# A hybrid encoder layer on eight cores: the gates' chain in float32, and the MLP's rectifier moved to ScalarE with another order of work

## Chip, cores and metric
One Trainium2 chip, all eight cores. Every core runs the same program on its own 128 of the 1024 tokens; there is no traffic between cores. The metric is the device time in microseconds (us) of the slowest core. The engines are TensorE (PE; its weight loads PEld), VectorE (DVE), ScalarE (ACT), GpSimd (POOL) and SyncE (SP), which issues the loads.

## What is computed
One layer over x (1, 1024, 1024) and 256 memory tokens, all float32, cut from the reference:

```python
h = x
h = h + parallel_mixer(rmsnorm(h, norm_mix_g), w_in, gla_w_gate, gla_b_gate, ...)
h = h + cross_attention(rmsnorm(h, norm_x_g), rmsnorm(mem, norm_mem_g), xa_w_q, xa_w_kv, xa_w_o)
h = h + jnp.square(jax.nn.relu(rmsnorm(h, norm_ffn_g) @ ffn_w1)) @ ffn_w2      # 1024 -> 4096 -> 1024
return rmsnorm(h, final_norm_g)

# in the mixer, the gated linear attention's decays:
log_a = jax.nn.log_sigmoid(g_lr @ w_gate + b_gate) / 16      # g_lr: (S, 16), w_gate: (16, 256)
```

The mixer is chunk-causal with a state carried forward: a token's state is the sum over all earlier tokens of their decayed keys times values.

## The kernel before
**Numbers.** Products are made in float32r, in three parts: every operand is split into a high part (`_hi`, written by ScalarE as a float32r copy) and a low part (`_lo`, what is left, written by VectorE), and TensorE does hi x hi, hi x lo and lo x hi (`three`, lines 1439 to 1441). In the profile the low part of weights is called `w_raw_lo`.

**Weights.** All large weights come as units of 128 x 2048 float32 (1 MB). For each unit SyncE issues the load (`load_unit`), ScalarE makes the high part (`split_to`), VectorE the low part (`lo_to`), and TensorE does 12 matmuls of 128x512. Rings of up to 13 raw and 8 high slots hold them; the order of units is fixed, and each engine's queue is written out by hand, with semaphores between queues. An instruction that waits holds all that stands behind it on its engine.

**Key stage** (the first 105 us). A core needs the state of all tokens before its own, so it goes over up to eight tiles n = 0 to 7 of 128 tokens. Per tile TensorE does `keys(n)` (48 matmuls of 272 or 256 columns), and inside them the gates of the tile before: `turn_glr` (transpose the low-rank gate input), `gates` (times `wg`), and `exponents` (running sums of the log gates `la`, a product with a triangular table and one with ones for the sums of whole tiles, `la_sum`). ScalarE makes `glr`, the log-sigmoid's logarithm (`gate_ln`), the exponentials (`key_decay`), the row norms of the next tile (`row_norm`, which gives `rstd`), tile copies (`xt_hi_of`) and a weight unit. VectorE makes `glr_t` (`glr_t_of`), `la` (`log_gate`), the decayed keys (`decayed_keys`, with the factors `kdr`), the low parts of tiles (`xt_lo_of`) and of a unit. `gates` and the table's part of `exponents` are float32r: `la` is split in `la_hi` and `la_lo`, and the gate product stacks three copies of 32 rows (`GATE_ROWS` = 96), so that one matmul does the three parts. The product with ones is float32. The stage ends with `turned_keys`, products of the decayed keys with the tokens' rows.

**Middle** (105 to 258.9 us): states, scores, mixer output, cross-attention.

**MLP** (from 258.9 us). Eight blocks b of 512 hidden columns. `up(b)` uses two units, `down(b)` two. TensorE's order is up 0 and 1, `turn_hidden(0)`, and then for each b: `up(b + 2)`, first half of `down(b)`, `turn_hidden(b + 1)`, second half of `down(b)`. A hidden block goes: `up` in PSUM, rectifier times the row's scale (`relu_of`, VectorE), square (`square_of`, ScalarE), transpose (`turn_hidden`), high part (`hid_hi_of`, ScalarE), low part (`hid_lo_of`, VectorE). Between these the two engines split units: VectorE's loop has, in the first turn, four units, relu 2, one unit, `hid_lo(1)`, and in each later turn three units, relu b + 1, one unit, `hid_lo(b)`.

Of the kernel before, what the change touches and what calls it, by code (L numbers as in the profile page):

```python
# [16 lines left out]
ALU = mybir.AluOpType  # L17
# [152 lines left out]
def build(nc, xt_in, xr_in, x_in, mem_in, w_in, wk_in, wg_in, consts_in, rope_in, gains_in, gfin_in, out):  # L170
    with ExitStack() as ctx:
# [33 lines left out]
        with ExitStack() as sums:  # L205
            later = sb("later", [P, P], F32R, sums)
# [42 lines left out]
        with ExitStack() as r3:  # L249
            tables = sb("tables", [P, NCONST - C_TABLES], F32, r3)  # L250
            rope_t = sb("rope_t", [P, TILES, 2, DK // 2], F32, r3)
            la_own = sb("la_own", [P, GK_COLS], F32, r3)
            la_hi = sb("la_hi", [P, 2, GK_COLS], F32R, r3)
            la_lo = sb("la_lo", [P, 2, GK_COLS], F32R, r3)
            wg_raw, wg = split_in_place("wg_raw", [P, GK_COLS], r3)
            glr = sb("glr", [P, 2, 3, QUADRANT], F32, r3)
            glr_t = sb("glr_t", [P, 2, P], F32R, r3)
            ln_t = sb("ln_t", [P, 2, GK_COLS], F32, r3)
            la = sb("la", [P, GK_COLS], F32, r3)
            la_sum = sb("la_sum", [P, 2, GK_COLS], F32, r3)  # L260
            ee = sb("ee", [P, 2, GK_COLS], F32, r3)
            k2 = sb("k2", [P, 2, 512], F32, r3)
            rot_a = sb("rot_a", [P, 256], F32, r3)
            rot_b = sb("rot_b", [P, 256], F32, r3)
            kdr = sb("kdr", [P, HEADS + 1], F32, r3)
# [60 lines left out]
        la_lo_ready = sem("la_lo_ready")  # L326
# [161 lines left out]
        def la_parts(n):  # L488

            return la_hi[:, n % 2, :], la_lo[:, n % 2, :]  # L490
# [31 lines left out]
        def _(sp):  # L522
# [35 lines left out]
            sp.dma_start(wg_raw[0:GATE_ROWS, :], wg_in).then_inc(wg_loaded, 16)  # L558
# [33 lines left out]
        @block.gpsimd  # L592
        def _(pool):
            G = nc.gpsimd
            chain = Chain(pool, pool_chain)
            G.memset(ones[:, :], 1.0).then_inc(fills, 1)

            G.memset(glr[:, :, :, :], 1.0).then_inc(fills, 1)

            pool.wait_ge(t_done, KT)  # L600
            G.memset(at[:, :, :], 0.0).then_inc(at_zeroed, 1)
            pool.wait_ge(mem_loaded, 16)
            G.tensor_tensor(yc[:, :], mem_raw[:, :, :].rearrange("p k n -> p (k n)"),
                            mem_raw[:, :, :].rearrange("p k n -> p (k n)"), ALU.mult).then_inc(mem_sq_ready, 1)
            pool.wait_ge(mem_sq_ready, 1)

            for n in (4 * N_MEM, 2 * N_MEM):
                chain.done(G.tensor_tensor(yc[:, 0:n], yc[:, 0:n], yc[:, n:2 * n], ALU.add))
            G.tensor_tensor(yc[:, 0:N_MEM], yc[:, 0:N_MEM], yc[:, N_MEM:2 * N_MEM], ALU.add).then_inc(mem_sum_ready, 1)

        @block.scalar
        def _(act):
# [52 lines left out]
            def glr_of(n):  # L665
                act.wait_ge(k_done, n + 1)
                act.wait_ge(rstd_ready, n + 1)
                if n > 1:
                    act.wait_ge(glr_turned, n - 1)
                else:  # L670
                    act.wait_ge(fills, 2)
                copy(glr[:, n % 2, :, 0:RANK], ps[:, n % 3, GK_COLS:KEY_A].unsqueeze(1).broadcast_to([P, 3, RANK]),
                     rstd[:, n:n + 1]).then_inc(glr_ready, 1)
# [38 lines left out]
            def row_norm(n):  # L712

                act.wait_ge(xr_loaded[n - 1], 16)
                chain.done(A.activation(gate[:, :], xr_raw[:, n - 1, :], ACT.Square, accum_out=stat[:, 16 + n:17 + n]))
                rsqrt(rstd[:, n:n + 1], stat[:, 16 + n:17 + n], D).then_inc(rstd_ready, 1)
# [234 lines left out]
            def square_of(b):  # L951
                act.wait_ge(relu_ready, b + 1)
                act_slot = yc[:, D + (b % 2) * 512:D + (b % 2 + 1) * 512]
                A.activation(act_slot, act_slot, ACT.Square).then_inc(hid_ready, 1)
# [8 lines left out]
            square_of(0)  # L963
            split_to(U_FF + 7)
            square_of(1)
            split_to(U_FF + 8)
            hid_hi_of(0)
            for b in range(1, NBLK):
                split_to(min(U_FF + 4 * b + 8, UNITS))
                if b + 1 < NBLK:  # L970
                    square_of(b + 1)
                split_to(min(U_FF + 4 * b + 9, UNITS))
                hid_hi_of(b)
# [13 lines left out]
        def _(dve):  # L987
# [53 lines left out]
            def log_gate(n):  # L1041

                dve.wait_ge(ln_ready, n + 1)

                dst = (la_own[:, :], la_sum[:, 1, :])[n] if n < 2 else la[:, :]
                V.scalar_tensor_tensor(dst, ps[:, GATE_BANK, 0:GK_COLS], 0.0, ln_t[:, n % 2, :], ALU.min, ALU.subtract)\
                    .then_inc(la_ready, 1)
                if n == 0:
                    return
                dve.wait_ge(la_ready, n + 1)  # L1050

                if n > 2:
                    dve.wait_ge(e_done, n - 1)
                hi, lo = la_parts(n)
                chain.done(V.tensor_copy(hi, dst))
                V.tensor_tensor(lo, dst, hi.bitcast(F32), ALU.subtract).then_inc(la_lo_ready, 1)
                if 1 < n < TILES - 1:
                    if n > 2:
                        dve.wait_ge(la_sum_ready, n - 2)
                    V.tensor_tensor(la_sum[:, n % 2, :], la_sum[:, (n - 1) % 2, :], dst, ALU.add).then_inc(la_sum_ready, 1)  # L1060

            def gate_weights():

                high, low = slice(0, 2 * QUADRANT), slice(2 * QUADRANT, GATE_ROWS)

                high_parts = glr_t[low, :, :].rearrange("p a b -> p (a b)")
                V.tensor_copy(wg[high, :], wg_raw[high, :])
                chain.done(V.tensor_copy(high_parts, wg_raw[low, :]))
                chain.done(V.tensor_tensor(wg[low, :], wg_raw[low, :], high_parts.bitcast(F32), ALU.subtract))

            def glr_t_of(n):

                dve.wait_ge(glr_turned, n + 1)
                if n > 1:
                    dve.wait_ge(z_done, n - 1)
                low = slice(QUADRANT, 2 * QUADRANT)
                chain.done(V.tensor_copy(glr_t[0:GATE_ROWS, n % 2, :], ps[0:GATE_ROWS, GATE_BANK, 0:P]))
                V.tensor_tensor(glr_t[low, n % 2, :], ps[low, GATE_BANK, 0:P], glr_t[low, n % 2, :].bitcast(F32), ALU.subtract)\
                    .then_inc(glr_t_ready, 1)
# [14 lines left out]
            def decayed_keys(n):  # L1094
# [10 lines left out]
                if n > 2:  # L1105
# [3 lines left out]
                V.tensor_scalar(kdr[:, 0:HEADS], consts[:, C_KDEC + n * HEADS:C_KDEC + (n + 1) * HEADS], r, r, ALU.mult, ALU.mult)  # L1109
                V.tensor_scalar(kdr[:, HEADS:HEADS + 1], r, r, None, ALU.mult)  # L1110
                rotate(dst[:, 256:512], ps[:, 3 + bank, 0:GK_COLS], n, rot_a[:, :], rot_b[:, :])
                V.tensor_tensor(heads(dst[:, 256:512]), heads(dst[:, 256:512]),
                                kdr[:, 0:HEADS].unsqueeze(2).broadcast_to([P, HEADS, DK]), ALU.mult)
                dve.wait_ge(ee_ready, n)
                V.scalar_tensor_tensor(dst[:, 0:256], ps[:, bank, 0:256], kdr[:, HEADS:HEADS + 1], ee[:, n % 2, :], ALU.mult, ALU.mult)\
# [272 lines left out]
            dve.wait_ge(rx_ready, 2)  # L1388

            def relu_of(b):  # L1390
                dve.wait_ge(up_done, b + 1)

                if b > 1:
                    dve.wait_ge(hid_turned, b - 1)
                V.tensor_scalar(yc[:, D + (b % 2) * 512:D + (b % 2 + 1) * 512], ps[:, b % 2, :], stat[:, 10:11], 0.0,  # L1395
                                ALU.mult, ALU.max).then_inc(relu_ready, 1)

# [33 lines left out]
        def _(pe):  # L1431
# [36 lines left out]
            def turn_glr(n):  # L1468
# [524 lines left out]
```

## Time and profile before

| | |
|---|---|
| time, median of 3 runs | 363.22 us (362.2 to 363.35) |
| profiled execution | 363.57 us; span of its slowest core 361.7 us (cores 359.5 to 361.7) |
| TensorE busy | 334.2 us (92%), 1864 matmuls |
| VectorE busy | 266.2 us (74%) |
| ScalarE busy | 224.2 us (62%) |
| loads | 79.42 MB, mean 220 GB/s |
| chain that ended last | PE 78%, DVE 7%, DMA 5%, ACT 4% |

The span is from the first to the last instruction of a core. Busy times are sums over instructions; TensorE's matmuls overlap, so its busy time is not time at its peak. In a row, "<-" ahead of a name says what ended the idle time of the instruction; "issue" means that the profile shows no releaser. A row's line is that of kernel.py; L618 is ScalarE's copy helper, L1012 VectorE's low part of a unit.

### The profile page before, as it was taken

To read this page: it belongs to the slowest core of one execution; us is meant where nothing else is said; L and a number is where in the kernel's file an instruction comes from. 1 tells how busy PE (TensorE), PEld (TensorE's weight loads), DVE (VectorE), ACT (ScalarE), POOL (GpSimd) and SP (SyncE) were. 2 spreads that over 40 slices of the span, in tenths; PEclk is the share of its full clock that TensorE was granted. 3 is DMA by queue.
4 is the path that set the end of the run, shared out by engine and by line. 5 is a ranking of instruction groups with operands and counts; after the bars stand their busy time and mean duration, and the time that the engine had idled before them with its cause. 6 is when DMAs were issued, how large, how long until landed. Compare 5 with 4: busy or idle time off the path is not lost.

```text
span 361.7 us, 4840 instructions; the slowest of 8 cores (359.5 to 361.7 us)
## 1 busy us (share of the span) xinstructions
PE 334.2 (92%) x1864; PEld 283.6 (78%) x1864; DVE 266.2 (74%) x342; ACT 224.2 (62%) x314; POOL 9.7 (3%) x11
## 2 busy tenths in 40 slices
PE   1698779999999999999999999999999999999893
PEld 1598778997788888887998888887777778888672
DVE  1554499889869973746689749596869999999913
ACT  3574967676278634345578286757679578877502
POOL 0000000000000016200000000000000000000000
PEclk9999999999999999999999999999999999999998
DMA  7999967336730002326799968967999999999201
GB/s 150 312 310 255 307 232 232 118 118 178 287 118 0 1 14 103 119 115 232 248 275 308 334 232 248 322 244 206 312 336 342 328 342 337 335 338 347 90 2 58
DMA packets 13526, 79.42 MB, mean 220 GB/s; under 512 B 1632, under 2 KB 1856, under 8 KB 5440
## 3 DMA queue, kind: packets, MB, share of 16 engines
q1 hardware_dynamic: 13360, 79.10, 66.7%
q8 instruction: 15, 0.25, 0.3%
q14 instruction: 7, 0.06, 0.1%
q10 hardware_dynamic: 144, 0.02, 0.0%
HBM read 78.59 MB, written 0.52 MB: 219 GB/s over the span
## 4 chain that ended last, share of the span: by engine, by line
PE 78%; DVE 7%; DMA 5%; ACT 4%; SPq 3%; issue 3%; ACTq 0%; DVEq 0%
PE ps L1439 24%; PE ps L1441 23%; PE ps L1440 23%; DMA xt_raw<-xt_in 5%; DVE w_raw_lo L1012 5%; PE ps L1597 3%; SPq L553 1%; ACT w_hi L618 1%; PE ps L1654 1%; PE ps L1658 1%; ACT a_hi L618 1%; PE ps L1493 1%; PE ps L1632 1%; DVE own_x_lo L1032 1%; DVE yc L1395 1%
## 5 line engine op out<-in xcount | busy, mean ns | idle before, releaser
L1012 DVE TENSOR_TENSOR w_raw_lo<-w_raw,w_hi 128x2048 fp32r<-128x2048 f32 x61 | 137.8, 2284 | 13.2 <-ACT w_hi L618 13.2
L618 ACT ACTIVATE w_hi<-w_raw 128x2048 fp32r<-128x2048 f32 x62 | 116.2, 1907 | 8.2 <-DMA w_raw<-w_in 8.2
L1439 PE MATMUL ps<-w_hi,a_hi 128*128 128x512 f32 (+1 forms) x232 | 92.7, 399 | 14.3 <-DVE w_raw_lo L1123 11.0
L1440 PE MATMUL ps<-w_raw_lo,a_hi 128*128 128x512 f32 (+1 forms) x232 | 90.5, 390 | 0.0
L1439 PEld LDWEIGHTS ps<-w_hi,a_hi 128*128 128x128 f32 x232 | 44.6, 192 | 26.0 <-issue 12.2
L1441 PE MATMUL ps<-w_hi,own_x_lo 128*128 128x512 f32 (+2 forms) x136 | 52.9, 389 | 0.0
L1440 PEld LDWEIGHTS ps<-w_raw_lo,a_hi 128*128 128x128 f32 x232 | 44.8, 193 | 8.1
L1441 PE MATMUL ps<-w_hi,a_lo 128*128 128x512 f32 x96 | 37.7, 393 | 0.0
L1439 PE MATMUL ps<-w_hi,xt_hi 128*128 128x272 f32 x112 | 33.3, 297 | 4.1 <-issue 3.0
L1440 PE MATMUL ps<-w_raw_lo,xt_hi 128*128 128x272 f32 x112 | 31.9, 285 | 0.0
L1441 PE MATMUL ps<-w_hi,xt_raw_lo 128*128 128x272 f32 x112 | 31.9, 285 | 0.0
L1441 PEld LDWEIGHTS ps<-w_hi,own_x_lo 128*128 128x128 f32 x136 | 26.7, 196 | 5.3
L1439 PEld LDWEIGHTS ps<-w_hi,xt_hi 128*128 128x128 f32 x112 | 21.3, 191 | 5.2 <-issue 5.2
L1439 PE MATMUL ps<-k_hi,xf_hi 128*128 128x512 f32 x56 | 22.5, 401 | 1.1 <-issue 1.1
L1441 PE MATMUL ps<-k_hi,xr_raw_lo 128*128 128x512 f32 x56 | 21.9, 390 | 0.0
L1440 PE MATMUL ps<-k_lo,xf_hi 128*128 128x512 f32 x56 | 21.8, 389 | 0.0
L1440 PEld LDWEIGHTS ps<-w_raw_lo,xt_hi 128*128 128x128 f32 x112 | 21.3, 190 | 0.1
L1441 PEld LDWEIGHTS ps<-w_hi,a_lo 128*128 128x128 f32 x96 | 18.0, 188 | 4.2
L1441 PEld LDWEIGHTS ps<-w_hi,xt_raw_lo 128*128 128x128 f32 x112 | 21.2, 189 | 0.0
L1439 PE MATMUL ps<-mem_hi,w_hi 128*128 128x256 f32 x64 | 18.5, 288 | 0.0
L1441 PE MATMUL ps<-mem_hi,w_raw_lo 128*128 128x256 f32 x64 | 18.0, 281 | 0.0
L1440 PE MATMUL ps<-mem_raw_lo,w_hi 128*128 128x256 f32 x64 | 18.0, 281 | 0.0
(219 smaller groups left out, 530.9 us busy)
## 6 DMA issues: line engine op xcount, KB each, us to landing
w_raw<-w_in SPq DMA_DIRECT2D x62, 1024.0 KB, 12.2
xt_raw<-xt_in SPq DMA_DIRECT2D x7, 512.0 KB, 9.0
xr_raw<-xr_in SPq DMA_DIRECT2D x7, 512.0 KB, 12.3
w_raw<-wk_in SPq DMA_DIRECT2D x3, 528.0 KB, 12.8
mem_raw<-mem_in SPq DMA_DIRECT2D x1, 1024.0 KB, 5.1
w_raw<-wk_in SPq DMA_DIRECT2D x2, 264.0 KB, 6.7
own_x<-xt_in SPq DMA_DIRECT2D x2, 256.0 KB, 5.6
h<-x_in SPq DMA_DIRECT2D x1, 512.0 KB, 11.8
```

The costliest lines, as they stand in the source:

```text
L553: sp.dma_start(w_raw[:, lo * KEY_COLS:hi * KEY_COLS], wk_in[:, lo * KEY_COLS:hi * KEY_COLS]).then_inc(wk_loaded[i], 16)
L618: return A.activation(dst, src, ACT.Copy, scale=scale)
L1012: V.tensor_tensor(lo_of(u), raw_of(u), hi_of(u).bitcast(F32), ALU.subtract).then_inc(w_lo_ready, 1)
L1032: last = V.scalar_tensor_tensor(a0_lo[:, c], own_x[:, c], gains[:, G_MIX + kt:G_MIX + kt + 1], a0_hi[:, c].bitcast(F32), ALU.mult, ALU.sub ...
L1395: V.tensor_scalar(yc[:, D + (b % 2) * 512:D + (b % 2 + 1) * 512], ps[:, b % 2, :], stat[:, 10:11], 0.0, ALU.mult, ALU.max).then_inc(relu_r ...
L1439: T.matmul(dst, a_hi, b_hi, start=start, stop=False)
L1440: T.matmul(dst, a_hi, b_lo, start=False, stop=False)
L1441: return T.matmul(dst, a_lo, b_hi, start=False, stop=stop)
L1493: last = T.matmul(dst, ones[:, :], la_sum[:, (n - 1) % 2, :], start=False, stop=True)
L1597: last = T.transpose(ps[:, bank, (col + b) * P:(col + b + 1) * P], src[:, b * P:(b + 1) * P], ident)
L1632: last = T.matmul(ps[:, bank, b * 2 * DV:(b + 1) * 2 * DV], src[0:CHUNK, b * P:(b + 1) * P], v_own[0:CHUNK, c:c + 2 * DV], start=True, sto ...
L1654: T.matmul(ps[:, bank, c], at[:, g * HEADS + hd, :], v_own[:, g * 512 + hd * DV:g * 512 + (hd + 1) * DV], start=True, stop=False, skip_gro ...
```

## The change
In the gates' chain: the low-rank input is copied once (32 columns instead of 3 x 32), transposed, and taken to SBUF by one VectorE copy; `gates` is one float32 matmul of 32 rows; `exponents` multiplies the float32 table with the float32 `la`, without the split, and waits for `la` itself. The sum of tiles (`gate_sum`) stands after it. `kdr` is made by ScalarE in `row_norm` for all tiles ahead. `later`, `la_hi`, `la_lo` and `gate_weights` go, and `wg_in` has 32 rows instead of 96. In the MLP: rectifier and square stand together on ScalarE (`hidden_of`), the rectifier as an activation Relu with the scale, and both engines' orders change: `hid_hi(b)` and `hid_lo(b)` come before hidden b + 1 and earlier among the units. TensorE's order stays.

```diff
-GATE_ROWS = 3 * QUADRANT
+GATE_ROWS = 32
...
-                copy(glr[:, n % 2, :, 0:RANK], ps[:, n % 3, GK_COLS:KEY_A].unsqueeze(1).broadcast_to([P, 3, RANK]),
-                     rstd[:, n:n + 1]).then_inc(glr_ready, 1)
+                copy(glr[:, n % 2, 0:RANK], ps[:, n % 3, GK_COLS:KEY_A], rstd[:, n:n + 1]).then_inc(glr_ready, 1)
...
             def row_norm(n):
-                rsqrt(rstd[:, n:n + 1], stat[:, 16 + n:17 + n], D).then_inc(rstd_ready, 1)
+                chain.done(rsqrt(rstd[:, n:n + 1], stat[:, 16 + n:17 + n], D))
+                squared = kdr[:, n, HEADS:HEADS + 1]
+                chain.done(A.activation(squared, rstd[:, n:n + 1], ACT.Square))
+                copy(kdr[:, n, 0:HEADS], consts[:, C_KDEC + n * HEADS:C_KDEC + (n + 1) * HEADS], squared).then_inc(rstd_ready, 1)
...
-            def square_of(b):
+            def hidden_of(b):
+                act.wait_ge(up_done, b + 1)
+                act.wait_ge(rx_ready, 2)
+
+                if b > 1:
+                    act.wait_ge(hid_turned, b - 1)
+                act_slot = yc[:, D + (b % 2) * 512:D + (b % 2 + 1) * 512]
+                A.activation(act_slot, ps[:, b % 2, :], ACT.Relu, scale=stat[:, 10:11]).then_inc(relu_ready, 1)
                 act.wait_ge(relu_ready, b + 1)
-                act_slot = yc[:, D + (b % 2) * 512:D + (b % 2 + 1) * 512]
                 A.activation(act_slot, act_slot, ACT.Square).then_inc(hid_ready, 1)
...
-            square_of(0)
+            hidden_of(0)
             split_to(U_FF + 7)
-            square_of(1)
+            hidden_of(1)
             split_to(U_FF + 8)
             hid_hi_of(0)
             for b in range(1, NBLK):
-                split_to(min(U_FF + 4 * b + 8, UNITS))
+                split_to(min(U_FF + 4 * b + 7, UNITS))
+                hid_hi_of(b)
+                split_to(min(U_FF + 4 * b + 9, UNITS))
                 if b + 1 < NBLK:
-                    square_of(b + 1)
-                split_to(min(U_FF + 4 * b + 9, UNITS))
-                hid_hi_of(b)
+                    hidden_of(b + 1)
...
-                dst = (la_own[:, :], la_sum[:, 1, :])[n] if n < 2 else la[:, :]
-                V.scalar_tensor_tensor(dst, ps[:, GATE_BANK, 0:GK_COLS], 0.0, ln_t[:, n % 2, :], ALU.min, ALU.subtract)\
-                    .then_inc(la_ready, 1)
...
-                hi, lo = la_parts(n)
-                chain.done(V.tensor_copy(hi, dst))
-                V.tensor_tensor(lo, dst, hi.bitcast(F32), ALU.subtract).then_inc(la_lo_ready, 1)
+                if n > 3:
+                    dve.wait_ge(e_done, n - 2)
+                V.scalar_tensor_tensor(la_of(n) if n else la_own[:, :], ps[:, GATE_BANK, 0:GK_COLS], 0.0, ln_t[:, n % 2, :],
+                                       ALU.min, ALU.subtract).then_inc(la_ready, 1)
+
+            def gate_sum(n):
+
+                dve.wait_ge(la_ready, n + 1)
+                if n > 2:
+                    dve.wait_ge(e_done, n - 1)
+                    dve.wait_ge(la_sum_ready, n - 2)
+                V.tensor_tensor(la_sum[:, n % 2, :], la_sum[:, (n - 1) % 2, :], la_of(n), ALU.add).then_inc(la_sum_ready, 1)
...
-                chain.done(V.tensor_copy(glr_t[0:GATE_ROWS, n % 2, :], ps[0:GATE_ROWS, GATE_BANK, 0:P]))
-                V.tensor_tensor(glr_t[low, n % 2, :], ps[low, GATE_BANK, 0:P], glr_t[low, n % 2, :].bitcast(F32), ALU.subtract)\
-                    .then_inc(glr_t_ready, 1)
+                V.tensor_copy(glr_t[0:GATE_ROWS, n % 2, :], ps[0:GATE_ROWS, GATE_BANK, 0:P]).then_inc(glr_t_ready, 1)
...
-                V.tensor_scalar(kdr[:, 0:HEADS], consts[:, C_KDEC + n * HEADS:C_KDEC + (n + 1) * HEADS], r, r, ALU.mult, ALU.mult)
-                V.tensor_scalar(kdr[:, HEADS:HEADS + 1], r, r, None, ALU.mult)
...
-            relu_of(0)
-            lo_to(U_FF + 5)
-            relu_of(1)
             lo_to(U_FF + 7)
             hid_lo_of(0)
             for b in range(1, NBLK):
+                lo_to(min(U_FF + 4 * b + 6, UNITS))
+                hid_lo_of(b)
                 lo_to(min(U_FF + 4 * b + 7, UNITS))
-                if b + 1 < NBLK:
-                    relu_of(b + 1)
-                lo_to(min(U_FF + 4 * b + 8, UNITS))
-                hid_lo_of(b)
...
-                pe.wait_ge(la_lo_ready, n)
+                if n == 1:
+                    pe.wait_ge(tables_loaded, 32)
+                pe.wait_ge(la_ready, n + 1)
                 dst = ps[:, GATE_BANK, 0:GK_COLS]
-                hi, lo = la_parts(n)
-                T.matmul(dst, later[:, :], hi, start=True, stop=False)
-                last = T.matmul(dst, later[:, :], lo, start=False, stop=n == 1)
+                last = T.matmul(dst, mixer_table(C_SUF, P), la_of(n), start=True, stop=n == 1)
...
-        "wg_in": np.ascontiguousarray(np.tile(gate_rows, (3, 1))),
+        "wg_in": np.ascontiguousarray(gate_rows),
```

## Rows read from the trace of the kernel before

**Rows 1.** Stretches: length, busy PE, PEld, DVE, ACT, POOL, clock, DMA, GB/s
```profile
9.00:34.40 25.40, 20.72 (x144) 19.61 (x144) 13.02 (x23) 15.25 (x31) 0.00 (x0) 1.00 0.97 292
...
57.10:86.80 29.70, 28.85 (x198) 26.61 (x199) 27.13 (x53) 21.28 (x39) 0.00 (x0) 1.00 0.39 133
...
105.00:258.90 153.90, 153.67 (x897) 130.55 (x896) 110.93 (x135) 92.64 (x136) 9.11 (x5) 1.00 0.58 188
...
290.30:344.10 53.80, 52.32 (x236) 42.42 (x237) 50.56 (x30) 39.01 (x29) 0.00 (x0) 1.00 0.86 295
```

**Rows 2.** Timeline of TensorE: start, duration, instruction, [idle before <-releaser]
```profile
43.44 0.36 PE L1439 MATMUL ps<-w_hi,xt_hi 128*128 128x272 f32 x1 [2.25 <-issue]
...
46.16 0.38 PE L1488 MATMUL ps<-la_hi,later 128*128 128x256 f32 x1 [1.02 <-DVE la_lo L1056]
...
51.31 0.39 PE L1480 MATMUL ps<-wg_raw_lo,glr_t 96*128 96x256 f32 x1 [1.18 <-DVE glr_t L1078]
...
57.14 0.37 PE L1439 MATMUL ps<-w_hi,xt_hi 128*128 128x272 f32 x1 [0.53 <-issue]
...
86.81 0.47 PE L1439 MATMUL ps<-k_hi,xf_hi 128*128 128x512 f32 x1 [0.82 <-issue]
...
93.81 0.47 PE L1439 MATMUL ps<-k_hi,xf_hi 128*128 128x512 f32 x1 [0.26 <-issue]
...
290.28 0.47 PE L1439 MATMUL ps<-w_hi,a_hi 128*128 128x512 f32 x1 [1.36 <-ACT a_hi L618]
...
344.11 0.47 PE L1439 MATMUL ps<-w_hi,a_hi 128*128 128x512 f32 x1 [1.50 <-issue]
```

**Rows 3.** Chain that ended last: start, time occupied, TensorE instructions
```profile
55.94 0.12 PE ps L1488
...
56.18 0.43 PE ps L1493 x2
...
103.83 0.43 PE ps L1552 x2
```

**Rows 4.** Key stage, groups by line: xcount, busy us, mean ns, idle
```profile
L1055 DVE CAST la_hi<-la 128x256 fp32r<-128x256 f32 x6 | 1.8, 294 | 0.2
...
L1056 DVE TENSOR_TENSOR la_lo<-la,la_hi 128x256 fp32r<-128x256 f32 x6 | 2.6, 426 | 0.2
...
L1078 DVE TENSOR_TENSOR glr_t<-ps,glr_t 32x128 fp32r<-32x128 f32 x8 | 2.3, 284 | 0.3
...
L1109 DVE TENSOR_SCALAR kdr<-consts,rstd 128x4 f32<-128x4 f32 x7 | 2.0, 284 | 0.0
```

**Rows 5.** Timelines of ScalarE and VectorE in the key stage
```profile
43.48 0.20 ACT L637 ACTIVATE rstd<-rstd 128x1 f32<-128x1 f32 x1
...
55.82 1.22 DVE L1039 TENSOR_TENSOR xt_raw_lo<-xt_raw,xt_hi 128x1024 fp32r<-128x1024 f32 x1
...
85.63 1.08 DVE L501 TENSOR_TENSOR xr_raw_lo<-xr_raw,xf_hi 128x896 fp32r<-128x896 f32 x1
```

**Rows 6.** Groups by line: rectifier, nearest ScalarE form, table load
```profile
L1395 DVE TENSOR_SCALAR yc<-ps,stat 128x512 f32<-128x512 f32 x8 | 6.0, 745 | 2.8 <-PE ps L1441 2.8
...
L618 ACT ACTIVATE mv_hi<-ps,stat 128x512 fp32r<-128x512 f32 x4 | 2.7, 684 | 8.8 <-PE ps L1441 8.8
...
L639 ACT ACT_TABLE_LOAD x1 | 1.3, 1283 | 0.7 <-PEq L1986 0.7
```

**Rows 7.** Timelines of VectorE and ScalarE around the first MLP stall
```profile
285.77 0.74 DVE L1395 TENSOR_SCALAR yc<-ps,stat 128x512 f32<-128x512 f32 x1
...
286.54 0.63 ACT L954 ACTIVATE yc<-yc 128x512 f32<-128x512 f32 x1 [4.33 <-DVE yc L1395]
...
289.49 0.69 DVE L1401 TENSOR_TENSOR a_lo<-ps,a_hi 128x512 fp32r<-128x512 f32 x1 [0.78 <-ACT a_hi L618]
...
289.36 5.51 ACT L618 ACTIVATE w_hi<-w_raw 128x2048 fp32r<-128x2048 f32 x3
...
290.10 6.68 DVE L1012 TENSOR_TENSOR w_raw_lo<-w_raw,w_hi 128x2048 fp32r<-128x2048 f32 x3
```

More of the change, by code:

```diff
@@ L143 @@
 XF_SLOTS = 3
-QUADRANT = 32
-GATE_ROWS = 3 * QUADRANT
+GATE_ROWS = 32
 KEY_LOADS = ((0, 1), (1, 2), (2, 4), (4, 6), (6, 8))
@@ L203, in build @@
         dec = sb("dec", [P, 2])
-        with ExitStack() as sums:
-            later = sb("later", [P, P], F32R, sums)
         rm_all = sb("rm_all", [P, N_MEM])
@@ L252, in build @@
             la_own = sb("la_own", [P, GK_COLS], F32, r3)
[L253 to L257, printed above, removed]
+            wg = sb("wg", [P, GK_COLS], F32, r3)
+            glr = sb("glr", [P, 2, GATE_ROWS], F32, r3)
+            glr_t = sb("glr_t", [P, 2, P], F32, r3)
             ln_t = sb("ln_t", [P, 2, GK_COLS], F32, r3)
-            la = sb("la", [P, GK_COLS], F32, r3)
+            la = sb("la", [P, 2, GK_COLS], F32, r3)
             la_sum = sb("la_sum", [P, 2, GK_COLS], F32, r3)
@@ L264, in build @@
             rot_b = sb("rot_b", [P, 256], F32, r3)
-            kdr = sb("kdr", [P, HEADS + 1], F32, r3)
+            kdr = sb("kdr", [P, TILES, HEADS + 1], F32, r3)
         with ExitStack() as r3:
@@ L325, in build @@
         la_ready = sem("la_ready")
-        la_lo_ready = sem("la_lo_ready")
         la_sum_ready = sem("la_sum_ready")
@@ L486, in xt_slot, with la_of @@
             return xt_raw[:, s, :], xt_hi[:, s, :], xt_lo[:, s, :]
-        def la_parts(n):
-            return la_hi[:, n % 2, :], la_lo[:, n % 2, :]
+        def la_of(n):
+            return la_sum[:, 1, :] if n == 1 else la[:, n % 2, :]
         def split_xf_lo(waiter, engine, f):
@@ L557, in _ @@
             sp.dma_start(consts[:, :], consts_in[:, 0:C_TABLES]).then_inc(consts_loaded, 16)
-            sp.dma_start(wg_raw[0:GATE_ROWS, :], wg_in).then_inc(wg_loaded, 16)
+            sp.dma_start(wg[0:GATE_ROWS, :], wg_in).then_inc(wg_loaded, 16)
             load_xt(2)
@@ L596, in _ @@
             G.memset(ones[:, :], 1.0).then_inc(fills, 1)
-            G.memset(glr[:, :, :, :], 1.0).then_inc(fills, 1)
+            G.memset(glr[:, :, :], 1.0).then_inc(fills, 1)
             pool.wait_ge(t_done, KT)
@@ L1043, in log_gate @@
                 dve.wait_ge(ln_ready, n + 1)
-                dst = (la_own[:, :], la_sum[:, 1, :])[n] if n < 2 else la[:, :]
-                V.scalar_tensor_tensor(dst, ps[:, GATE_BANK, 0:GK_COLS], 0.0, ln_t[:, n % 2, :], ALU.min, ALU.subtract)\
-                    .then_inc(la_ready, 1)
-                if n == 0:
-                    return
+                if n > 3:
[3 more added lines that the diff above has]
+            def gate_sum(n):
                 dve.wait_ge(la_ready, n + 1)
@@ L1053, in log_gate @@
                     dve.wait_ge(e_done, n - 1)
-                hi, lo = la_parts(n)
-                chain.done(V.tensor_copy(hi, dst))
-                V.tensor_tensor(lo, dst, hi.bitcast(F32), ALU.subtract).then_inc(la_lo_ready, 1)
[L1057 to L1069, printed above, removed]
+                    dve.wait_ge(la_sum_ready, n - 2)
+                V.tensor_tensor(la_sum[:, n % 2, :], la_sum[:, (n - 1) % 2, :], la_of(n), ALU.add).then_inc(la_sum_ready, 1)
             def glr_t_of(n):
@@ L1075, in glr_t_of @@
                     dve.wait_ge(z_done, n - 1)
-                low = slice(QUADRANT, 2 * QUADRANT)
-                chain.done(V.tensor_copy(glr_t[0:GATE_ROWS, n % 2, :], ps[0:GATE_ROWS, GATE_BANK, 0:P]))
-                V.tensor_tensor(glr_t[low, n % 2, :], ps[low, GATE_BANK, 0:P], glr_t[low, n % 2, :].bitcast(F32), ALU.subtract)\
-                    .then_inc(glr_t_ready, 1)
+                V.tensor_copy(glr_t[0:GATE_ROWS, n % 2, :], ps[0:GATE_ROWS, GATE_BANK, 0:P]).then_inc(glr_t_ready, 1)
             def rotate(dst, src, tile, a, b):
@@ L1107, in decayed_keys @@
                     dve.wait_ge(k2_lo_ready, n - 2)
-                V.tensor_scalar(kdr[:, 0:HEADS], consts[:, C_KDEC + n * HEADS:C_KDEC + (n + 1) * HEADS], r, r, ALU.mult, ALU.mult)
-                V.tensor_scalar(kdr[:, HEADS:HEADS + 1], r, r, None, ALU.mult)
                 rotate(dst[:, 256:512], ps[:, 3 + bank, 0:GK_COLS], n, rot_a[:, :], rot_b[:, :])
                 V.tensor_tensor(heads(dst[:, 256:512]), heads(dst[:, 256:512]),
-                                kdr[:, 0:HEADS].unsqueeze(2).broadcast_to([P, HEADS, DK]), ALU.mult)
+                                kdr[:, n, 0:HEADS].unsqueeze(2).broadcast_to([P, HEADS, DK]), ALU.mult)
                 dve.wait_ge(ee_ready, n)
-                V.scalar_tensor_tensor(dst[:, 0:256], ps[:, bank, 0:256], kdr[:, HEADS:HEADS + 1], ee[:, n % 2, :], ALU.mult, ALU.mult)\
+                V.scalar_tensor_tensor(dst[:, 0:256], ps[:, bank, 0:256], kdr[:, n, HEADS:HEADS + 1], ee[:, n % 2, :], ALU.mult, ALU.mult)\
                     .then_inc(k_used, 1)
@@ L1128, in _ @@
             dve.wait_ge(consts_loaded, 16)
-            dve.wait_ge(wg_loaded, 16)
-            gate_weights()
             for n in range(TILES):
@@ L1137, in _ @@
                     dve.wait_ge(tables_loaded, 32)
-                    chain.done(V.tensor_copy(later[:, :], mixer_table(C_SUF, P)))
                 if n >= 4:
@@ L1144, in _ @@
                     log_gate(n - 1)
+                if n >= 3:
+                    gate_sum(n - 1)
                 if n == 2:
@@ L1387, in _ @@
             lo_to(U_FF + 4)
[L1388 to L1396, printed above, removed]
             def hid_lo_of(b):
@@ L1474, in turn_glr @@
                     pe.wait_ge(ee_ready, n - 1)
-                T.transpose(ps[0:GATE_ROWS, GATE_BANK, 0:P], glr[:, n % 2, :, :].rearrange("p q c -> p (q c)"), ident)\
+                T.transpose(ps[0:GATE_ROWS, GATE_BANK, 0:P], glr[:, n % 2, :], ident)\
                     .then_inc(glr_turned, 1)
             def gates(n):
+                if n == 0:
+                    pe.wait_ge(wg_loaded, 16)
                 pe.wait_ge(glr_t_ready, n + 1)
@@ L1961 @@
     gate_rows = np.concatenate([np.asarray(gla_w_gate)[0], np.asarray(gla_b_gate)], axis=0)
-    gate_rows = np.pad(gate_rows, ((0, QUADRANT - RANK - 1), (0, 0)))
+    gate_rows = np.pad(gate_rows, ((0, GATE_ROWS - RANK - 1), (0, 0)))
     consts, ropes = shape_constants()
```

## The prediction

> **What bounds the kernel now.** I read the spans of the cores first: the slowest, core 1, spans 361.7 us. The profiled execution took 363.57 us, 1.9 us around the span; the median of the runs is 363.22. Sums below are made on the span and then taken off the median.
>
> The table by stretches comes next [rows 1]. The granted clock is 1.00 in all of its rows, so the clock is no part of the story. TensorE is busy 28.85 of 29.70 us in the second half of the key stage, 153.67 of 153.90 from there to the MLP, and 52.32 of 53.80 in the bulk of the MLP, where VectorE (50.56) is close behind. ScalarE has 39.01 there. So the time is TensorE's work plus its stalls: a microsecond put on TensorE costs one, and taking work off VectorE or ScalarE pays only where a stall waits for it.
>
> The stalls are the bracketed times in TensorE's timeline [rows 2]. In the key stage: 2.25 us before tile 4 (43.44), 1.02 at `exponents(2)` (46.16, for `la_lo`), 1.18 at `gates(3)` (51.31, for `glr_t`), 0.53, 0.82 and 0.26 at 57.14, 86.81 and 93.81. The last three carry "issue", but VectorE's timeline names them: `xt_lo_of(5)` runs 55.82 to 57.04, and the first low part of the reloaded rows 85.63 to 86.71 [rows 5]. In the MLP: 1.36 us at 290.28 and 1.50 at 344.11. Both are the first matmul of a `down`, number 1 and number 6, and both wait for `hid_lo`. [rows 7] show the first: VectorE splits four weight units, then does relu 2 (285.77); ScalarE can only then square (286.54), splits one more unit, copies `hid_hi`, and `hid_lo` starts at 289.49, 9 us after TensorE turned that hidden block (280.0). Both engines stand behind the rectifier, which is not needed until the next turn. A restart costs 0.1 us more than its bracket.
>
> **TensorE's new work.** A float32 matmul of 128x256 is two instructions that occupy 0.43 us (`exponents`' third one at 56.18, and 103.83, which has the same table as stationary or moving operand); a float32r one occupies 0.12 [rows 3]. `exponents` goes from 0.12 + 0.12 + 0.43 to 0.43 + 0.43, +0.19 each, seven times (the first, without a sum, from 0.24 to 0.43). `gates` goes from one of 0.12 to 32 contracted rows in float32. No row has that form; lower bound 0.12 (no growth), upper 0.59 (the whole duration of such a pair); I take 0.43, because the rows at hand are paid by columns, not rows: +0.31, eight times. In all 3.8 us, and the transposes are unchanged. What falls before tile 4 (43.44) is covered by the 2.25 us stall there.
>
> **VectorE's relief in the key stage** [rows 4]: per tile `la_hi` 0.29, `la_lo` 0.43, the second `glr_t` operation 0.28, the two `kdr` ones (0.28 and a smaller one, 0.4 together); at their pitch about 1.4 us. Three weight operations at the start and `later` go as well, under the loads. **ScalarE's addition**: in `row_norm` the exponential is now waited for, then a square of one column and a copy of four. The nearest, the 128x1 exponential, takes 0.20 [rows 5]; waits included I take 0.45 per tile (0.3 to 0.6).
>
> **Key stage, replayed.** I go through the engines' timelines once, shifting each instruction by what stands before it on its own engine and by what it waits for. `wg_in` shrinks by 64 KB ahead of the tile-3 load in a full queue: at 292 GB/s [rows 1] -0.2 us. Tile 3's exponents no longer wait for `la_lo`, so ScalarE's chain to tile 4 also starts 0.2 earlier: tile 4 at 43.24. `la(2)` comes 0.25 later (+0.45 from `row_norm`, -0.2), but `exponents(2)` needs it directly, without the split: it starts at 45.65 instead of 46.16 and ends 0.3 earlier in spite of the longer matmul. VectorE drops the split, so `own_x_lo`, the unit and `glr_t` are done 0.7 earlier; `gates(3)` -0.74, its end -0.44, the end of `exponents(3)` -0.4. `xt_lo_of(5)` is then finished at 55.25, before TensorE asks (56.2), so 0.53 plus restart go too: -1.0 at tile 5. Tiles 5, 6 and 7 have no stall to hide in: +0.5 each (0.31 + 0.19), so the shift is +0.5 at 86.0. The stall there (0.82 + 0.1) goes, as VectorE, at most held by the later logs of tile 6, ends its part at 86.1 and TensorE asks at 86.5: shift -0.4. Last gates +0.31, stall at 93.81 gone -0.4, last exponents +0.19: **-0.4** leaving the stage (bounds: -1.6 with gates at 0.12, +0.4 with gates at 0.59 on the five on the path). The loop that could get in the way, from `ee` over the unit, the tile, `row_norm` and the logs to the next exponents, has 3 us of slack per tile against the 0.45.
>
> **Middle, 105 to 258.9.** Nothing changes in it and it is TensorE's [rows 1]: the shift passes through.
>
> **MLP, replayed.** VectorE loses 0.66 us per block, ScalarE gains a Relu from PSUM with a per-partition scale; the copy of that form takes 0.684 against the rectifier's 0.745 on VectorE [rows 6]. ScalarE's block becomes 4 splits at 1.84 [rows 7], 0.5, 0.55 and 0.6, about 9.1 us, against TensorE's 11.5. VectorE's is 4 x 2.2 + 0.6 = 9.4. Head: relu 0 and square 0 sit where they were (up 0 ends 268.4), relu 1 ends its square at 272.7; `hid_lo(0)` is at 275.1 instead of 276.4, needed at 277. Then VectorE splits three units before `hid_lo(1)`, where it now splits five and does a relu, and `hid_hi(1)` stands ahead of `hidden_of(2)`: `hid_hi(1)` at 280.8 (right after its turn), `hid_lo(1)` at 282.3 to 282.9, needed at 288.6. The unit for it is split by 285.1. The stall of 1.36 + 0.15 goes. Per block afterwards: turn, 1.1 us to the start of `hid_lo`, needed 8.8 us later; hidden b+1 is ready 5.5 us after the turn, needed at 11.5. At `down(6)` the same: `hid_lo(6)` about 338.5, needed 340.7: 1.50 + 0.15 go. Sum **-3.2**. Loads don't cut in: all weights are in by the time the queue's last one, behind them, lands (about 337), and the last unit is wanted after 349.
>
> Span 361.7 - 0.4 - 3.2 = 358.1; median 363.22 - 3.6 = **359.7**.
>
> **Rivals.**
> (a) The forecast, 0.62, own range 358.6 to 361.0.
> (b) The key stage's stalls are not VectorE's, or ScalarE's addition holds them: TensorE pays 5 x 0.5 = +2.5, the MLP gives -3.2: 362.5, "same". "Issue" as releaser speaks for it, the matching ends on VectorE against: 0.10.
> (c) Only one MLP stall goes: -0.4 - 1.6: 361.2. For it: the Relu now waits for its matmuls at the head of ScalarE's queue, with the splits of the next units behind it (about 1 us before relu 0, at 267.4). Against: those units are wanted 5 us later: 0.12.
> (d) The float32 gate matmul costs little more than before: -1.2 more, 358.5: 0.08.
> (e) The new order does nothing, since loads or TensorE's own order set the two stalls: -0.4, 362.8, "same". The bracket at 290.28 names ScalarE's copy, not a load: 0.04.
> (f) Slower: ScalarE becomes the MLP's bound. It decides when a Relu adds over 2.4 us beyond my price. A table load before and after each would: it takes 1.28 [rows 6]; two of them and 0.5 of lost overlap make the block 12.2, 7 x 0.7 = +4.7 with both stalls kept: 367.5. The kernel loads one set by hand at the start and never another: 0.04.
> The Trainium skill (ScalarE: Activation LUTs, Table sets) says that relu is filler in every set, which speaks against (f). Its Rules for kernel authors say to use VectorE, not ScalarE, for relu, since it can be up to about 3 times faster per element in bf16; the rows here have ScalarE at 0.684 and VectorE at 0.745 for float32 from PSUM, and by a Relu three times as dear (2.2 us) ScalarE's block would be 10.7, still under 11.5, with the same 359.7.
>
> **Numbers.** About 0.3% (1.1 us) is what a measurement here tells from no change. Faster: (a), (c), (d), 0.82; same: (b), (e), 0.13; slower: (f) and a worse (b), 0.05. The range leaves out most of (b), (e), (f): 358.2 to 361.9; its ends are the bounds of the gates' price and (c).
>
> **What would show it.** The profile after has no bracket at the first matmul of `down(1)` and `down(6)`; ScalarE's Relu at about 0.69; `gates` in two instructions of 0.43; no stall at the starts of tile 5 and of the turned keys; tiles 5 to 7 half a microsecond longer. MLP from first to last matmul 93.7 us instead of 96.9. Wrong if a new bracket stands before a turn of a hidden block (relu late) or a unit's split (ScalarE late), or if the key stage ends later than before.

## The result: 361.4 us, and where the time came from

The changed kernel takes 361.42 us (median of 7), the kernel before 363.31 (7 runs beside it): ratio 0.9954, 95% interval 0.9943 to 0.9965. So it is faster by 1.9 us (1.7 by the ratio): in the direction forecast, by about half of the 3.6 forecast, near the upper end of the range, and closer to rival (c)'s 361.2 than to (a)'s 359.7. In one of the seven runs, and in some runs of e5, e6, e7 and e11 below, one die ran slower at a lower clock; the ratios leave these runs out, the medians in us do not, which matters for e6 alone (358.65 without them).

The changed kernel's trace first. Its stretches, core 7 (the slowest), the MLP cut at the same places of the work (columns as in [rows 1]):

```profile
260.50:291.90 31.40, 31.27 (x141) 25.30 (x142) 28.71 (x22) 28.73 (x28) 0.00 (x0) 1.00 1.00 333
291.90:345.70 53.80, 53.80 (x247) 43.95 (x246) 44.53 (x24) 40.02 (x33) 0.00 (x0) 1.00 0.87 294
```

TensorE is busy all 53.80 us, where [rows 1] has 52.32. In the whole of its timeline after 30 us only three brackets are left:

```profile
43.64 0.36 PE L1407 MATMUL ps<-w_hi,xt_hi 128*128 128x272 f32 x1 [1.56 <-issue]
...
46.13 0.70 PE L1459 MATMUL ps<-la,tables 128*128 128x256 f32 x2 [0.80 <-DVE la L1049]
...
51.08 0.69 PE L1450 MATMUL ps<-wg,glr_t 32*128 32x256 f32 x2 [0.82 <-DVE glr_t L1065]
```

The five others of [rows 2], three in the key stage and two in the MLP, are gone. VectorE's and ScalarE's timelines at the place of [rows 7] (the whole trace lies 1.6 us later there) show why the first is:

```profile
281.94 0.58 ACT L612 ACTIVATE a_hi<-ps 128x512 fp32r<-128x512 f32 x1
...
283.87 0.68 DVE L1374 TENSOR_TENSOR a_lo<-ps,a_hi 128x512 fp32r<-128x512 f32 x1
...
286.02 0.68 ACT L954 ACTIVATE yc<-ps,stat 128x512 f32<-128x512 f32 x1
```

`hid_lo(1)` runs 7 us before `down(1)` wants it, and the rectifier comes after it. So far as forecast. The loss is elsewhere, at the gate product:

```profile
60.43 0.19 PEld L1409 LDWEIGHTS ps<-w_hi,xt_raw_lo 128*128 128x128 f32 x1
60.54 0.28 PE L1409 MATMUL ps<-w_hi,xt_raw_lo 128*128 128x256 f32 x1
60.75 0.29 PEld L1450 LDWEIGHTS ps<-wg,glr_t 32*128 32x128 f32 x2
60.75 0.69 PE L1450 MATMUL ps<-wg,glr_t 32*128 32x256 f32 x2
61.37 0.19 PEld L1407 LDWEIGHTS ps<-w_hi,xt_hi 128*128 128x128 f32 x1 [0.33 <-issue]
61.38 0.40 PE L1407 MATMUL ps<-w_hi,xt_hi 128*128 128x272 f32 x1
61.48 0.19 PEld L1408 LDWEIGHTS ps<-w_raw_lo,xt_hi 128*128 128x128 f32 x1
61.61 0.29 PE L1408 MATMUL ps<-w_raw_lo,xt_hi 128*128 128x272 f32 x1
```

Matmuls of this stage follow each other at 0.12. Without a gate product the last row would stand at 60.79; it stands at 61.61, so the product takes 0.82 of TensorE's time. I had 0.43. The weight loads (PEld) tell the rest. Ordinarily a load starts 0.11 us ahead of its matmul, beside the matmuls already running (60.43 for the matmul at 60.54). The 32-row load starts together with its product, 0.21 after the last 128-row matmul has started, and the next 128-row load stands idle for 0.33 and starts at 61.37, together with its matmul too.

**A measure free of the start.** Below, "turn n" is the transposition of tile n's low-rank input (`turn_glr(n)`, n = 0 to 7; it stands inside the keys of tile n + 1). The cores begin their first tile at different times (first low-rank turn at 23.6 to 25.6 us before, 21.9 to 25.6 after, by how fast the first loads came), and the metric takes the slowest. I therefore count from each core's first low-rank turn (L1475 before, L1443 after). First and last turn of cores 5 and 1 of the kernel before, and of core 7 after:

```profile
L1475 PE MATMUL ps<-consts,glr x8: 270/271/273, 23.7 to 88.8; 128*96 128x128 f32 x8
```
```profile
L1475 PE MATMUL ps<-consts,glr x8: 270/271/272, 24.7 to 91.1; 128*96 128x128 f32 x8
```
```profile
L1443 PE MATMUL ps<-consts,glr x8: 270/270/272, 25.6 to 92.3; 128*32 128x128 f32 x8
```

That is 65.1 us on core 5, 66.4 on core 1, and 66.7 after. Core 1, on which I had made the replay, was one of two cores (1 and 7) on which TensorE waited for tile 3, whose load came late (1.1 us on core 1: there ScalarE's copy of the tile had waited 3.3 for the load); the other six had 65.1 to 65.5. After, all but one have 66.7. So the key stage became longer by 1.3 to 1.6 us, where I had it shorter.

### The profile page after: what moved, and what is told of

It reads as the page before. It is cut to its first block, busy times and chain, and to the rows that moved or that the text cites. A ratio compares the mean times of both kernels' runs of the same rounds, so it can differ in the third digit from the quotient of the medians.

```text
span 359.6 us, 4835 instructions; the slowest of 8 cores (355.8 to 359.6 us)
## 1 busy us (share of the span) xinstructions
PE 339.1 (94%) x1872; PEld 287.5 (80%) x1872; DVE 250.3 (70%) x294; ACT 232.7 (65%) x336; POOL 9.6 (3%) x11
## 3 DMA queue, kind: packets, MB, share of 16 engines
q1 hardware_dynamic: 13296, 79.03, 66.8%
## 4 chain that ended last, share of the span: by engine, by line
PE 90%; ACT 3%; DMA 3%; DVE 1%; issue 1%; SPq 0%; DVEq 0%; ACTq 0%
PE ps L1407 28%; PE ps L1409 27%; PE ps L1408 27%; PE ps L1567 3%; DMA w_raw<-wk_in 3%; PE ps L1450 1%; PE ps L1624 1%; PE ps L1628 1%; PE ps L1459 1%; ACT w_hi L612 1%; ACT a_hi L612 1%; DVE own_x_lo L1034 1%; PE ps L1463 1%; PE ps L1602 1%; PE ps L1615 0%
## 5 line engine op out<-in xcount | busy, mean ns | idle before, releaser
L1407 PE MATMUL ps<-w_hi,xt_hi 128*128 128x272 f32 x112 | 34.6, 309 | 1.6 <-issue 1.6
L1409 PE MATMUL ps<-k_hi,xr_raw_lo 128*128 128x512 f32 x56 | 21.9, 390 | 0.0
L1408 PE MATMUL ps<-k_lo,xf_hi 128*128 128x512 f32 x56 | 21.9, 390 | 0.0
L612 ACT ACTIVATE a_hi<-ps 128x512 fp32r<-128x512 f32 x14 | 8.3, 594 | 19.8 <-PE ps L1567 19.8
```

Source lines behind the costliest of these rows:

```text
L612: return A.activation(dst, src, ACT.Copy, scale=scale)
L1407: T.matmul(dst, a_hi, b_hi, start=start, stop=False)
L1408: T.matmul(dst, a_hi, b_lo, start=False, stop=False)
L1409: return T.matmul(dst, a_lo, b_hi, start=False, stop=stop)
```

## The experiments

All were compared with the kernel before, run on the same chip beside them; its medians there were 362.44 (beside e1 to e4), 362.68 (e5 to e8) and 363.19 (e9 to e11). The table gives, as medians over the cores of the profiled execution: the time from first to last low-rank turn (key), from the turn of hidden block 0 to that of block 7 (MLP), and from the first low-rank turn to the core's end (all).

| kernel | us, median | ratio, 95% interval | key | MLP | all |
|---|---|---|---|---|---|
| before | 363.31 | 1 | 65.4 (six cores 65.1 to 65.5) | 76.06 | 336.3 (lowest 335.7) |
| the change | 361.42 | 0.9954 (0.9943 to 0.9965) | 66.7 | 72.36 | 334.0 |
| e1 MLP part only | 359.27 | 0.9916 (0.9901 to 0.9931) | 65.1 | 72.35 | 332.3 |
| e2 gates' part only | 364.75 | 1.0070 (1.0054 to 1.0086) | 66.7 | 76.07 | 337.8 |
| e3 product over 128 rows | 358.44 | 0.9893 (0.9871 to 0.9915) | 64.7 | 72.35 | 332.0 |
| e4 MLP order only | 358.82 | 0.9902 (0.9884 to 0.9919) | 65.1 | 72.73 | 332.7 |
| e5 rectifier moved only | 359.69 | 0.9914 (0.9887 to 0.9941) | 65.1 | 73.46 | 333.2 |
| e6 product in float32r | 359.30 | 0.9897 (0.9877 to 0.9917) | 64.7 | 72.36 | 332.0 |
| e7 `kdr` on VectorE | 359.87 | 0.9929 (0.9912 to 0.9946) | 66.2 | 72.35 | 333.5 |
| e8 product over 64 rows | 359.94 | one run | 66.8 | 72.35 | 334.1 |
| e9 e3 and e7 | 358.50 | 0.9878 (0.9850 to 0.9906) | 64.6 | 72.35 | 331.6 |
| e10 e6 and e7 | 358.11 | 0.9859 (0.9836 to 0.9882) | 63.8 | 72.35 | 330.9 |
| e11 the change again | 361.01 | 0.9944 (0.9923 to 0.9964) | 66.7 | 72.36 | 334.2 |

The medians in us come from several chips and hold a starting scatter of 2 us or more, so they are not compared across the groups; the last column settles what a few tenths are. Single cores that waited for a late load in tiles 2 to 4 are in the medians of "key" and "all", which moves them by about 0.5 at most.

**e1, one part alone: the MLP's.** The kernel before with `hidden_of` and both new orders, nothing of the gates.

> The kernel before with only the MLP's part of the change (rectifier on ScalarE, new order). Theory A (the two parts add; the MLP gives 3.7 us and the gates' chain costs 1.7 on most cores): 359.6 us, ratio 0.990, turn of hidden block 0 to turn of block 7 at 72.7 us where before has 76.4. Rival B (the gates' chain also gives, and what differs from the forecast is only which core is the slowest): 360.2 or more, because the key stage's own gain of 0.4 is then missing.

Measured 359.27 (ratio 0.9916), MLP 72.35. Theory A; the MLP gives 3.7 us.

**e2, the other part: the gates'.** The changed kernel with `relu_of`, `square_of` and the old orders.

> The kernel before with only the gates' chain in float32. Theory A: 365.0 us, ratio 1.005, the last low-rank turn 66.7 us after the first on nearly all cores, where before has 65.1 to 65.5 on six of them. Rival B (forecast's key stage, -0.4): 362.9 us, ratio 0.999.

Measured 364.75, ratio 1.0070, slower beyond its interval; key 66.7. Theory A; B, my forecast of this stage, is refuted. The two parts add: -3.7 and +1.5 to +2.0 against -1.8 to -2.3 for the whole in the "all" column.

**e3, the rows of the gate product.**

```diff
+            G.memset(wg[GATE_ROWS:2 * GATE_ROWS, :], 0.0).then_inc(fills, 1)
+            G.memset(wg[2 * GATE_ROWS:P, :], 0.0).then_inc(fills, 1)
-                T.matmul(ps[:, GATE_BANK, 0:GK_COLS], glr_t[0:GATE_ROWS, n % 2, :], wg[0:GATE_ROWS, :],
+                T.matmul(ps[:, GATE_BANK, 0:GK_COLS], glr_t[:, n % 2, :], wg[:, :],
```

> The changed kernel with the float32 gate product over 128 rows, the upper 96 of the weights zero. Theory C (the product is dear because it has 32 rows: 0.83 us occupied per product in the trace of the changed kernel, where float32 products of 128 rows occupy 0.43): 0.43 per product, six of them on the path, 2.0 to 2.4 us less than the changed kernel's 361.4, so 359.2. Rival D (float32 between float32r products costs 0.4 more wherever it stands alone, whatever its rows): no change, 361.4.

Measured 358.44, "all" 332.0, 2.0 less than the change. TensorE's timeline of core 2:

```profile
66.22 0.28 PE L1413 MATMUL ps<-w_hi,xt_raw_lo 128*128 128x256 f32 x1
66.33 0.59 PE L1455 MATMUL ps<-wg,glr_t 128*128 128x256 f32 x2
66.57 0.47 PE L1411 MATMUL ps<-w_hi,xt_hi 128*128 128x272 f32 x1
66.89 0.29 PE L1412 MATMUL ps<-w_raw_lo,xt_hi 128*128 128x272 f32 x1
```

From 66.22 to 66.89 are 0.67, of which 0.24 are two ordinary pitches: 0.43 for the product. Four times the rows, half the time. Theory C; D is refuted. The edit also widens the transposition from 32 to 128 columns, but that is not it: the transposition takes 0.23 in the change (58.37 to 58.60) and 0.24 here (64.04 to 64.28).

**e8, 64 rows** (as e3, with the first of the two memsets and slices of 64; core 2).

> The changed kernel with the float32 gate product over 64 rows. Theory J (TensorE pays a fixed price of about 0.4 us for going to a tile of fewer rows and back, as the 64-row products at 153.78 us in the trace of the kernel before do, 1.25 us for two where 0.86 would be their passes): 0.83 us per product as with 32 rows, first to last low-rank turn 66.7 us. Rival K (the price falls with the rows used): between 0.43 and 0.83, 65.5 to 66 us.

```profile
59.18 0.28 PE L1411 MATMUL ps<-w_hi,xt_raw_lo 128*128 128x256 f32 x1
59.39 0.70 PE L1453 MATMUL ps<-wg,glr_t 64*128 64x256 f32 x2
60.02 0.39 PE L1409 MATMUL ps<-w_hi,xt_hi 128*128 128x272 f32 x1
60.25 0.28 PE L1410 MATMUL ps<-w_raw_lo,xt_hi 128*128 128x272 f32 x1
```

1.07 less 0.24: 0.83 again. For 32 and 64 rows the price is the same, per visit to the smaller tile and not per row: theory J. The kernel before had shown it, at two products of 64 rows (core 1; 1.25 us for both, where their passes are 2 x 0.43):

```profile
153.46 0.39 PE L1441 MATMUL ps<-w_hi,own_x_lo 128*128 128x512 f32 x1
153.78 0.73 PEld L1632 LDWEIGHTS ps<-v_own,gla_o 64*128 64x128 f32 x4 [0.36 <-issue]
153.78 1.13 PE L1632 MATMUL ps<-v_own,gla_o 64*128 64x256 f32 x4
```

The Trainium skill has the rule (TensorEngine Tiling (Array Packing), Key Properties): "Mode switching requires drain". This case's traces agree for the rows, with 0.39 to 0.40 us for a switch there and back, all of it measured on float32 products. A float32r product of 96 rows pays nothing: 0.12 in the kernel before and in e6; a float32r product of 64 rows or fewer was not run. A stationary operand of 32 columns (the transposition, 128*32) pays nothing either: 0.23, as with 96 columns before.

**e6, the product in float32r.** The changed kernel with `gate_weights`, the three stacked copies and the second operation of `glr_t_of` back.

> The changed kernel with the gate product as before it (float32r, 96 stacked rows, 0.12 us), exponents in float32 and kdr on ScalarE kept. Theory C (the 32-row product is what the gates' chain lost): 0.7 us less for each of six products on the path than the changed kernel, 357.3. Rival G (VectorE, with its second operation on glr_t back, again stands ahead of tile 5 and of the turned keys): those stalls return at 0.3 to 0.8, 358.3.

Measured "all" 332.0: 2.0 less, neither figure quite, and no more than e3. From turn 4 to 5 it takes 9.70 us, from turn 5 to 6 9.95 (tiles 5 to 6 and 6 to 7 in the expectation of e10), and 12.76 from turn 6 to 7, where e10 has 9.70, 9.71 and 12.46. So two small stalls of 0.24 and 0.30 are left; their names are in the trace (core 2). The first:

```profile
69.16 0.67 ACT L613 ACTIVATE q_own<-ps,rstd 128x512 f32<-128x512 f32 x1
...
69.69 0.28 PE L1425 MATMUL ps<-w_hi,xt_raw_lo 128*128 128x256 f32 x1
69.98 0.47 PE L1423 MATMUL ps<-w_hi,a_hi 128*128 128x512 f32 x1
```

TensorE's next own product may only start when ScalarE has copied `q_own` out of its bank; it starts 0.15 after the end of that copy (69.83), on all eight cores, and the copy stands behind the two `kdr` operations. The second is the start of the turned keys, at 83.66, 0.11 after the end of VectorE's first low part of the reloaded rows; VectorE had waited 0.50 for ScalarE's logs at the start of that turn's work (79.47).

**e7, the factors.** `kdr` back from ScalarE's `row_norm` to VectorE's `decayed_keys`.

> The changed kernel with kdr made on VectorE as before it. Theory H (ScalarE's 0.45 us per tile ahead of the logs delays the one exponents product that waits, in tile 4): 0.3 to 0.45 less than the changed kernel, 361.0. Rival I (it is worth nothing, TensorE's own work sets the stage): 361.4; VectorE's 0.4 per tile fits in its idle time.

"All" 333.5, 0.5 less, all of it between the turns of tiles 2 and 3 (9.9 us, 10.5 in the change). Theory H. ScalarE's timeline of the change has what it paid:

```profile
43.68 0.20 ACT L631 ACTIVATE rstd<-rstd 128x1 f32<-128x1 f32 x1
43.91 0.20 ACT L711 ACTIVATE kdr<-rstd 128x1 f32<-128x1 f32 x1
44.15 0.30 ACT L612 ACTIVATE kdr<-consts,kdr 128x4 f32<-128x4 f32 x1
44.35 0.37 ACT L655 ACTIVATE ln_t<-ps 128x256 f32<-128x256 f32 x1
```

0.67 from the start of the last `rstd` operation (the exponential of [rows 5]) to the start of the gates' first operation, 0.11 in the kernel before (41.25 to 41.36 on core 5).

**e4 and e5, order or engine.** e4 has the new order with `relu_of(b + 1)` on VectorE right behind `hid_lo_of(b)`; e5 has `hidden_of` on ScalarE in the place where `square_of` stood, and VectorE's old order without the rectifier.

> The kernel before with the new order of the MLP, and the rectifier left on VectorE, placed behind hid_lo. Theory E (the order alone removes both stalls, the rectifier's engine is of no matter): MLP as in the first run of this call, 359.6 to 359.9. Rival F (VectorE needs the 0.66 us per block that the rectifier takes): one or both stalls stay, 361 to 363.

> The kernel before with the rectifier moved to ScalarE next to its square, and the MLP's order as it was (hidden b + 1 ahead of hid_hi b on ScalarE, five units ahead of hid_lo 1 on VectorE). Theory E (the order removes the stalls, the engine is worth little): both first-of-down stalls stay in some size, turn 0 to turn 7 at 75 to 76 us, time 362.0 to 362.4. Rival F (the move alone frees VectorE enough): 72.4 us and 359.3, as with both.

MLP 72.73 and 73.46, of 76.06. Each alone takes most: 3.3 and 2.6, together 3.7. For e4 theory E holds: the order removes both stalls, and moving the rectifier adds 0.4, all of it between the turns of hidden blocks 0 and 1 (9.07 us with the rectifier on VectorE, before and in e4; 8.7 with it on ScalarE, in e5 and the change). For e5 it fails: with the rectifier gone from VectorE, the stall at `down(1)` goes without any new order (F). What stays is at `down(6)`, on six of eight cores; core 6:

```profile
340.17 0.47 PE L1429 MATMUL ps<-w_hi,a_hi 128*128 128x512 f32 x1 [0.98 <-issue]
```

In that order ScalarE's `hid_hi(6)` stands behind the splits of the last units, and ScalarE waited for their loads (10.1 us in 11 waits in this MLP, where the change has 0.5 in one). That the loads cause it was not tried by itself.

**e9, e10, e11, the parts put together.**

> The changed kernel with the float32 gate product over 128 rows (upper weights zero) and kdr on VectorE again. If the two costs found so far, the small tile (2.0 us) and ScalarE's addition ahead of tile 4 (0.5), are separate, first low-rank turn to the end is 331.5 us (changed kernel 334.0, 128 rows alone 332.0), and the time about 2.5 us under the changed kernel's. If VectorE, with 0.4 more per tile, again holds a tile: 332.0 or more.

> The changed kernel with the gate product in float32r over 96 rows and kdr on VectorE again. Separate costs: 331.5 us from the first low-rank turn to the end. VectorE as the limit (tile 6 to 7 took 9.95 us instead of 9.7 when only the product was in float32r): tiles grow to 10 us and the total is 332.0 to 332.5.

> The changed kernel itself, unedited, on the same chip as the two others, to compare with them: 334.0 us from the first low-rank turn to the end on seven or eight cores, ratio to the kernel before 0.995; on the reading that the kernel before has one or two cores held by a late load in some executions, the ratio may lie between 0.993 and 0.997.

e9: 331.6 (331.0 on the best cores, the spread from late loads), as two separate costs. e10: 330.9, better than either reading; with `kdr` on VectorE, which gives VectorE more work, both stalls of e6 are gone. So G is wrong on the cause: ScalarE's `kdr` operations held TensorE, at the bank of `q_own` and through the logs. In e10 the copy of `q_own` is done 0.54 before TensorE wants its bank, and the turned keys start 0.15 behind the matmul ahead of them, 0.45 in e6. In e3, where each tile is 0.3 longer on TensorE, the same operations cost nothing there (10.03, 10.03 and 12.75 us; e9 has the same). The intervals of e9 and e10 overlap; the steps between turns tell them apart, 64.1 us in sum on a core without a late load in e9, 63.5 in e10, 65.1 before. e10 is the fastest kernel here: 358.11, 1.4% under the kernel before, 0.9% under the change (ratios 0.9859 and 0.9944 on one chip). It is the MLP part, the float32 exponents and the dropped split of `la`, and neither the float32 gate product nor ScalarE's factors.

## Why the prediction was wrong

The direction came out right because the MLP gave more than the key stage lost; the sign of the key stage was wrong. (Two sums are slightly off as well: 363.22 - 3.6 is 359.6, and with five gate products on the path at 0.12 the lower bound of the key stage is near -1.95, not -1.6. Neither changes the account.)

- **What bounds the kernel**: right. The differences between the runs, read between turns, are TensorE's work or stalls of it. Of the stalls that I blamed on VectorE, five went (the 0.26 one is back in e6 and e10, which give VectorE the second operation on `glr_t` again: in e10, core 5, its low part ends at 89.12 and TensorE starts at 89.23); those at `exponents(2)` and `gates(3)` shrank, from 1.02 to 0.80 and from 1.18 to 0.82.
- **MLP, -3.2**: right in mechanism, measured -3.7 (e1). `hid_lo(1)` was placed at 282.3 and ran at 282.3 on that scale. Missing were 0.4 us between the turns of blocks 0 and 1, which the rectifiers on VectorE cost too (e4 leaves them there and keeps the 0.4, e5 moves them and loses it). Relu on ScalarE: 0.675 measured, 0.684 taken.
- **`exponents`, +0.19 each**: right; 0.43 per product.
- **`gates`, "+0.31, eight times"**: the step that failed. It is +0.70: the product takes 0.82 and not 0.43, because the switch to a tile of 32 rows and back adds 0.39 (e3 and e8). "The rows at hand are paid by columns, not rows" held for the passes and left the switch out; my upper bound, 0.59, was below the truth, as I had called a duration a bound without looking for a row of few partitions. In e3 five of the seven steps between turns are 0.33 to 0.39 shorter and one 0.19, 2.0 us in all; the rest stands in a stall.
- **"What falls before tile 4 is covered by the 2.25 us stall there"**: failed too. That stall is the end of a chain that starts at the exponentials of tile 1, right after TensorE's product, and runs through ScalarE's queue to the low part of tile 4 (change, core 7; TensorE starts at 43.64, first row above):

```profile
36.81 0.39 ACT L673 ACTIVATE ee<-ps 128x256 f32<-128x256 f32 x1 [1.61 <-PE ps L1459]
...
42.31 1.23 DVE L1041 TENSOR_TENSOR xt_raw_lo<-xt_raw,xt_hi 128x1024 fp32r<-128x1024 f32 x1 [3.65 <-ACT xt_hi L612]
```

  The chain is 6.83 us long here (36.81 to 43.64) and in the kernel before (34.38 to 41.21 on core 5), so what TensorE is late at its start, tile 4 is late. On the six cores without a late tile 3 the step from turn 1 to turn 2 grew from 6.57 to 7.20 and the next did not shrink by it; in e3 it is 6.81, and the next is again the same (10.48). On core 1 the wait for tile 3's load swallowed it.
- **The core**: I replayed the slowest core of one execution, which owed 1.2 us to a late load. On it the change took 3.5 us off the span (361.7 to 358.2), nearly my 3.6, but by luck: 0.5 of it is an earlier first turn, and 1.3 the load that was not late again. On a typical core it took 1.8 to 2.3 from the first turn on. The slowest core after was another, with the latest start.
- **ScalarE's +0.45**: 0.56, and not hidden behind the shorter chain: 0.5 on the path between turns 2 and 3 (e7).
- **`wg_in`, -0.2**: can't be seen under a start that scatters by 2 us.
- **Rivals**: (c) named the size, for a wrong reason; both MLP stalls went. (b)'s cause was half true: five stalls were VectorE's, but ScalarE's addition held tile 4 by 0.5, and TensorE paid more than the stalls returned. (f) didn't occur: the trace after has one table load, at its start. The Trainium skill (ScalarE: Activation LUTs, Table sets) counts relu among the fillers of every set, and the trace agrees.

Sum of the corrections on a typical core: -3.6 - 0.5 + 2.0 (e3) + 0.5 (e7) is -1.6; measured -1.8 to -2.3 on the "all" column. The 0.2 to 0.7 between them are not explained one by one.

## What to carry to other kernels

Look up a new matmul by its tile (rows x columns), not by its columns alone: here a float32 product of 32 or 64 rows among full-height ones cost 0.39 to 0.40 us more than one of 128 rows, and filling it up with zero rows took that away (e3). Make the replay on a typical core, and take the slowest core's own load waits out of it. A small piece of work that stands ahead of a long queue was worth more moved back than moved to another engine here (3.3 against 2.6 us); either was nearly enough.

## What the hardware showed that I had not expected

A float32 product of 128x256 occupied 0.83 us with 32 or 64 contracted rows and 0.43 with 128, among 128-row matmuls; in float32r, 96 rows occupied 0.12, like 128. For eight such products that is 2.0 us of a 361 us kernel.
